# Moving sixteen scoring matmuls of the first token tile beside its expert calls, and a shorter wait for the first gathers

## The chip, the cores and the metric

The kernel runs on one core of a Trainium2 chip. It is one launch, and the metric is the time of that launch on the device in microseconds (us). Each instruction runs on one of the core's engines, each with a queue that it works through in order: TensorE (PE in the profile), VectorE (DVE), ScalarE (ACT), GpSimd (POOL) and SyncE (SP). An engine that waits for a semaphore holds everything behind that wait in its own queue.

## What is computed

The reference is one inference step of a decoder layer. The prompt has 1024 tokens (eight tiles of 128), the samples 32. The change touches only the last stage, the PEER expert mixer:

```python
def one(xt):                                   # xt: one tile of 128 tokens, normalised
    q = (xt @ w_query).reshape(blk, PEER_HEADS, 2, D_KEY // 2)          # 8 heads
    s = jnp.einsum('thcd,cnd->thcn', q, sub_keys)                       # scores against 2 x 128 keys
    s1, i1 = lax.top_k(s[:, :, 0], 16);  s2, i2 = lax.top_k(s[:, :, 1], 16)
    cand = s1[..., :, None] + s2[..., None, :]          # 256 sums a head
    sc, pos = lax.top_k(cand.reshape(blk, PEER_HEADS, 256), 16)
    ...
    g = jax.nn.softmax(sc, axis=-1)
    u = expert_u[idx]
    act = gelu(jnp.einsum('thkd,td->thk', u, xt))
    vv = expert_v[idx]
    return jnp.einsum('thk,thkd->td', g * act, vv)
```

So every token reads 8 x 16 = 128 rows of `expert_u` and of `expert_v`, 1024 floats each.

## The kernel before

The stages `project` and `attend` come first and are the same in both kernels. `experts` is the last stage and the longest. It works through eight prompt tiles of 128 calls each, and a last one for the 32 sample tokens.

**A call.** POOL issues one indirect DMA (a gather, line 2510) that brings one expert row pair (u and v, 8 KB) for each of 128 partitions into one of the eight slots of `ring`, so 1 MB. DVE forms the dot product of u with the token's row (`tensor_tensor_reduce`, line 2628; I call it the dot of call c, with c counted from 0). ACT turns two dots into gelu, coefficient and a diagonal matrix `diag` (lines 2557, 2560, 2566). PE multiplies `diag` into `acc` with the v half of the slot (line 2688), for two calls at once: pair q is calls 2q and 2q+1. The end of pair q sets `v_used` to q+1, and POOL's gather of call c waits for `v_used` of (c-8)//2+1. After pair q, gathers up to call 2q+9 may therefore start, and none beyond.

**The side work.** Beside the calls of a tile k, the front of the next tile runs in small steps: Python generators, one for each engine, advanced one step behind each call (`next(side, None)`). I count steps from 0: on DVE step s stands right behind the dot of call s, on PE and ACT steps 2q and 2q+1 stand behind pair q. `pause(n)` is n empty steps. The generators are `front_tensor`, `front_scalar` and `front_vector`: transposes of the mixed rows into `pt` (`turn`), their copies to `aT` (`take`, half on ACT and half on DVE), the output projection (16 matmuls, line 1737), the residual adds on DVE (line 1825), the norm (ACT square and root, DVE line 1831, which signals `m_ready`), a second `turn` and `take`, the scoring (4 groups of 8 matmuls into `pk[0..3]`, line 1767; a group is a pair of heads, 512 columns), and the search on DVE (`search`, four times 13 steps). Then `copy_rows` on PE, the exponentials and gates on ACT and the index copies on DVE prepare the next tile.

**The start of the stage.** Tile 0 has no tile before it. Its front runs alone. `w_query` is first loaded into the ring's slots (`wqT`) and folded with the keys into `w2` on PE (`fold_queries`, 16 blocks, two in each slot), with copies out of PSUM by ACT and DVE. The first group of heads is scored after the first four blocks (it needs all of them only in its own columns), then blocks 4 to 15 are folded, then tile 0's rows are copied out, then groups 1, 2 and 3 are scored. Only behind that stand the seeding of `acc` (line 2671) and pair 0. Beside tile 0 run `front(1)`, and `rest_vector`, `rest_scalar` and `few_tensor`: the searches of groups 1 to 3 and of the sample tokens. `few_tensor` scores the sample tokens, four narrow matmuls a step (line 1967).

## Time and profile before

| | us |
|---|---|
| median of 3 runs | 3619.85 (3616.92 to 3624.68) |
| the profiled execution, its own time | 3622.24 |
| its span in the profile | 3620.6 |
| PE busy | 2243.5 (62%) |
| DVE busy | 2217.7 (61%) |
| ACT busy | 1178.6 (33%) |
| POOL busy | 1274.6 (35%) |
| chain that ended last: gathers into the ring | 38% of the span |

The times stand on one profiled execution, whose span is 1.6 us shorter than its own time. An engine's busy share says little here: the stages before the experts, which begin at about 784 us, have other limits. In the expert stage the 16 DMA engines are nearly always busy. The rows further down come from that part: the windows show busy time, granted TensorE clock (1.00 is 2.4 GHz, 0.5 is 1.2 GHz) and DMA share in a stretch, the timelines single instructions in order of time, with the idle time of the engine ahead of them in brackets and what ended it.

### The profile page before, as it was taken

Reading aid. Unit: us, or ns where it says so; the run is one execution under the profiler, and the core shown is the slowest. Engines: PE = TensorE matmul, PEld = TensorE weight load, DVE = VectorE, ACT = ScalarE, POOL = GpSimd, SP = SyncE. Lnnn points to the kernel's source line nnn. Section 1 sums busy time; section 2 is a strip of 40 time slices with the busy share of each in tenths; the row PEclk is TensorE's granted clock in tenths of the full one; section 3 lists DMA queues with packets and bytes.
Section 4 is the critical chain, followed back from the end, with each engine's and each line's share of the span. In section 5 each row is a group of like instructions: output and inputs, shape, how many; then the busy total and the mean of one; then the engine's idle time right before and its main releaser. Section 6 shows DMA issues by size and latency. Waiting matters only on the chain.

```text
span 3620.6 us, 33678 instructions
## 1 busy us (share of the span) xinstructions
PE 2243.5 (62%) x9892; PEld 770.6 (21%) x9892; DVE 2217.7 (61%) x5337; ACT 1178.6 (33%) x3713; POOL 1274.6 (35%) x1243
## 2 busy tenths in 40 slices
PE   8999967869563654456355545644563654467775
PEld 3556533435110111011011101100110111012222
DVE  5335334525988558746855875586578557855555
ACT  2122214423433322422242232224222322344444
POOL 0000012301444444444434444444444443434442
PEclk9899978989675766567566757656675766577787
DMA  2211138955999999999999999999999999999997
GB/s 101 72 51 62 55 117 291 367 216 201 415 417 421 420 421 420 414 418 420 415 409 421 419 413 418 421 412 406 422 421 414 410 421 415 411 398 415 417 415 329
DMA packets 216450, 1260.05 MB, mean 348 GB/s; under 512 B 28677, under 2 KB 31450, under 8 KB 80882
## 3 DMA queue, kind: packets, MB, share of 16 engines
q0 software_dynamic: 165008, 1147.82, 77.2%
q1 hardware_dynamic: 46170, 101.78, 7.8%
q10 hardware_dynamic: 5088, 8.30, 0.7%
q8 instruction: 78, 1.28, 0.1%
q14 instruction: 106, 0.87, 0.1%
HBM read 1238.27 MB, written 24.05 MB: 349 GB/s over the span
## 4 chain that ended last, share of the span: by engine, by line
DMA 40%; PE 15%; DVE 8%; issue 7%; ACT 5%; POOL 3%; ACTq 0%; POOLq 0%; DVEq 0%; SPq 0%
DMA ex_ring<-in_expert_uv,ex_idx_cur 38%; PE ex_acc L2688 6%; PE ex_pk L2254 3%; DVE ex_ring L2628 3%; POOL ex_ring L2510 3%; PE ex_pk L1767 2%; ACT ex_diag L2566 2%; ACT ex_coef L2560 2%; DMA ex_ring<-in_expert_uv,ex_idx_few 1%; PE ex_pk L2122 1%; ACT ex_act_out L2557 1%; PE ex_pt L1737 1%; DVE ex_work L1911 1%; DVE ex_work L1904 1%; PE ex_acc L2671 0%
## 5 line engine op out<-in xcount | busy, mean ns | idle before, releaser
L2628 DVE CUSTOM_DVE_ANT_0 ex_ring<-ex_ring,ex_rows 128x1024 f32<-128x1024 f32 x1056 | 1291.4, 1224 | 846.6 <-DMA ex_ring<-in_expert_uv,ex_idx_cur 811.3
L2510 POOL DMA_INDIRECT ex_ring<-in_expert_uv,ex_idx_cur x1024 | 1140.3, 1114 | 1585.6 <-PE ex_acc L2688 1345.4
L2688 PE MATMUL ex_acc<-ex_ring,ex_diag 128*32 128x512 f32 x4096 | 826.5, 894 | 1106.0 <-ACT ex_diag L2566 1105.9
L2557 ACT ACTIVATE ex_act_out<-ex_dots 128x2 f32<-128x2 f32 x528 | 107.3, 203 | 1699.8 <-DVE ex_dots L2628 1688.6
L2688 PEld LDWEIGHTS ex_acc<-ex_ring,ex_diag 128*32 128x32 f32 x4096 | 97.8, 129 | 1770.0 <-ACT ex_diag L2566 1720.4
L2566 ACT ACTIVATE ex_diag<-ex_pick_row,ex_coef 128x32 f32<-128x32 f32 x1056 | 281.9, 314 | 50.5 <-ACT ex_coef L2560 1.5
L2560 ACT ACTIVATE ex_coef<-ex_act_out,ex_gate_cur 128x1 f32<-128x1 f32 x1024 | 245.6, 286 | 16.8
L1767 PE MATMUL ex_pk<-ex_w,ex_aT 128*128 128x512 f32 x512 | 249.8, 630 | 0.0
L340 PE MATMUL pj_bank<-pj_aT,pj_wbuf 128*128 128x512 f32 x512 | 226.8, 598 | 5.1 <-DVE pj_aT L529 5.1
L2254 PE MATMUL ex_pk<-ex_w,ex_aT 128*128 128x512 f32 x256 | 135.0, 674 | 25.9 <-issue 25.9
L1737 PE MATMUL ex_pt<-ex_wo,ex_aT 128*128 128x512 f32 x256 | 130.6, 654 | 9.2 <-DMA ex_wo<-in_w_out 9.2
L1767 PEld LDWEIGHTS ex_pk<-ex_w,ex_aT 128*128 128x128 f32 x512 | 95.8, 199 | 159.6 <-issue 159.5
L340 PEld LDWEIGHTS pj_bank<-pj_aT,pj_wbuf 128*128 128x128 f32 x512 | 96.3, 191 | 122.4 <-issue 117.6
L344 PE MATMUL pj_bank<-pj_wbuf,pj_aT 128*128 128x512 f32 x256 | 115.3, 606 | 0.0
L2628 DVE DVE_READ_ACCUMULATOR2_ANT ex_dots<- 128x1 f32 x1056 | 86.8, 82 | 0.0
L1412 ACT ACTIVATE at_s<-at_s,at_mn 128x128 f32<-128x128 f32 (+7 forms) x64 | 49.1, 769 | 97.7 <-DVE at_mn L1311 92.8
L2254 PEld LDWEIGHTS ex_pk<-ex_w,ex_aT 128*128 128x128 f32 x256 | 51.3, 212 | 113.4 <-issue 113.4
L1737 PEld LDWEIGHTS ex_pt<-ex_wo,ex_aT 128*128 128x128 f32 x256 | 50.2, 209 | 95.0 <-issue 95.0
L1207 POOL DMA_DIRECT2D at_ring<-in_cache_kT x64 | 35.0, 546 | 96.6 <-issue 95.4
L2122 PE MATMUL ex_pk<-ex_m,ex_ident 128*32 128x512 f32 x448 | 67.3, 755 | 2.8 <-ACT ex_rows L2145 2.8
L2557 ACT ACT_TABLE_LOAD x50 | 64.2, 1283 | 5.7 <-DVE ex_dots L2628 4.9
L1207 POOL DMA_DIRECT2D at_ring<-in_cache_v x64 | 35.0, 546 | 85.5 <-issue 77.6
(422 smaller groups left out, 2517.6 us busy)
## 6 DMA issues: line engine op xcount, KB each, us to landing
at_ring<-in_cache_kT POOLq DMA_DIRECT2D x64, 256.0 KB, 7.0
at_ring<-in_cache_kT SPq DMA_DIRECT2D x64, 256.0 KB, 8.4
at_ring<-in_cache_v SPq DMA_DIRECT2D x64, 256.0 KB, 8.9
at_ring<-in_cache_v POOLq DMA_DIRECT2D x64, 256.0 KB, 6.1
ex_ring<-in_expert_uv,ex_idx_cur POOLq DMA_INDIRECT x1024, 13.4
pj_wbuf<-in_w_in SPq DMA_DIRECT2D x6, 2048.0 KB, 9.9
ex_ring<-in_w_queryT SPq DMA_DIRECT2D x4, 2048.0 KB, 16.4
pj_aT<-in_xT_all SPq DMA_DIRECT2D x4, 1024.0 KB, 12.1
```

Source lines behind the costliest of these rows:

```text
L340: mm = pe.matmul(out[:], w[:, k, i * P:(i + 1) * P], aT[:, k, half * 512:(half + 1) * 512], start=(k == 0), stop=(k == KT - 1))
L344: mm = pe.matmul(out[:], aT[:, k, tile(i)], w[:, k, :], start=(k == 0), stop=(k == KT - 1))
L1737: mm = pe.matmul(pt[n][:], aT[:, c, :], wo[:, c, n * 512:(n + 1) * 512], start=(c == 0), stop=(c == KT - 1))
L1767: mm = pe.matmul(pk[n][:].rearrange("p j n -> p (j n)"), aT[:, c, :], w2[:, c, n * 512:(n + 1) * 512], start=(c == 0), stop=(c == KT - 1))
L2122: mm = pe.matmul(bank[quarter(q), :], ident[:, quarter(j)], m[:, n * 512:(n + 1) * 512], start=True, stop=True, tile_position=(0, q * SUB))
L2254: mm = pe.matmul(pk[half][0:n].rearrange("p j n -> p (j n)"), aT[:, c, 0:n], wg[:, c, half * 512:(half + 1) * 512], start=(c == 0), stop=( ...
L2510: pool.indirect_dma_start(ring[:, c % RING, :], None, t["expert_uv"], bass.IndirectOffsetOnAxis((idx_cur[k % 2] if k < LAST else idx_few)[ ...
L2557: act.activation(act_out[:, half, :], dots[:, half, :], ACT.Gelu).then_inc(gelu_done, 1)
L2560: act.activation(coef[:, half, p:p + 1], act_out[:, half, p:p + 1], ACT.Copy, scale=(gate_cur[k % 2] if k < LAST else gate_few)[:, i + p:i ...
L2566: ins = act.activation(diag[:, half, p, :], pick_row[:], ACT.Copy, scale=coef[:, half, p:p + 1])
L2628: dve.tensor_tensor_reduce(out=u, in0=u, in1=rows[:, j, :], scale=1.0, scalar=0.0, op0=ALU.mult, op1=ALU.add, accum_out=dots[:, q % HALVES ...
L2688: mm = pe.matmul(acc[n][quarter(j), :], diag[:, q % HALVES, p, :], ring[:, c % RING, D + n * 512:D + (n + 1) * 512], start=False, stop=las ...
```

## The change

It makes three edits.

1. Tile 0's groups 2 and 3 (its last four heads) are no longer scored ahead of pair 0. They are the first eight steps of `front_tensor(pe, 1)`, two matmuls a step, in place of four empty steps. `few_tensor` gets 16 empty steps ahead of it.
2. The pauses of the three fronts of tile 1 are set anew. Those of the later tiles stay.
3. POOL no longer waits, ahead of its first gather, for the copy of the last folded block. Each of the first eight gathers waits for the fold of the two blocks that it overwrites.

```diff
+        def score(pe, n, each):
+            for c in range(KT):
+                mm = pe.matmul(pk[n][:].rearrange("p j n -> p (j n)"), aT[:, c, :], w2[:, c, n * 512:(n + 1) * 512],
+                               start=(c == 0), stop=(c == KT - 1))
+                if c == KT - 1:
+                    mm.then_inc(scored, 1)
+                if c % each == each - 1:
+                    yield
...
-            yield from pause(4)
+            if k == 1:
+                for n in range(2, 4):
+                    yield from score(pe, n, 2)
+            else:
+                yield from pause(4)
             pe.wait_ge(x_in, 32 * (k + 1))
             turn()
...
-            yield from pause(18)
+            yield from pause(18 if k != 1 else 13)
             pe.wait_ge(m_ready, k + 1)
             turn()
...
+            if k == 0:
+                yield from score(pe, 0, 1)
+                fold_queries(pe, 4, 2 * PH)
+                fold_out(pe, 2 * PH - 2)
+                fold_out(pe, 2 * PH - 1)
+                copy_rows(pe, 0, range(GRP))
+                yield from score(pe, 1, 1)
+                return
             for n in range(4):
...
-            yield from pause(48)
+            yield from pause(48 if k != 1 else 44)
             pe.wait_ge(ranked, PAIRS * (k + 1))
             copy_rows(pe, k, (0, 1))
...
         def front_scalar(act, k):
...
-            yield from pause(8)
+            yield from pause(8 if k != 1 else 20)
             take(2 * k + 1)
...
-            yield from pause(12)
+            yield from pause(12 if k != 1 else 10)
             take(2 * k + 2)
...
-            yield from pause(71)
+            yield from pause(71 if k != 1 else 62)
...
         def front_vector(dve, k, v):
...
-            yield from pause(10)
+            yield from pause(10 if k != 1 else 22)
             take(2 * k + 1)
...
-            yield from pause(6)
+            yield from pause(6 if k != 1 else 2)
             dve.wait_ge(rooted, k + 1)
...
-            yield from pause(14)
+            yield from pause(14 if k != 1 else 13)
             for n in range(PAIRS):
...
         def few_tensor(pe):
+            yield from pause(2 * KT)
             pe.wait_ge(ranked, 1)
...
                 pool.iota(iota_i, pattern=[[1, TOPK]], base=0, channel_multiplier=0).then_inc(iota_up, 1)
-                fold_out(pool, 2 * PH - 1)
                 for k in range(TILES):
...
                         if c >= RING:
                             pool.wait_ge(v_used, (c - RING) // PAIR + 1)
+                        else:
+                            pool.wait_ge(folded, 2 * (c + 1))
```

The steps of tile 1's front, counted from 0 as above, come out like this:

| what | before | now | waits for |
|---|---|---|---|
| PE, first `turn` | 4 | 8 | the tile's rows from DMA |
| ACT / DVE, first `take` | 8 / 10 | 20 / 22 | first `turn` |
| PE, output projection begins | 12 | 16 | both first `take`s |
| DVE, residual adds | 24, 28 | 36, 40 | projection |
| ACT, square and root | 30 | 42 | both adds |
| DVE, norm (`m_ready`) | 38 | 46 | root |
| PE, second `turn` | 40 | 39 | norm |
| ACT / DVE, second `take` | 42 / 46 | 52 / 54 | second `turn` |
| PE, scoring begins | 48 | 47 | both second `take`s |
| DVE, four searches; last scores ranked | 60; 107 | 67; 114 | scoring |
| PE, `copy_rows` | 116 | 111 | last scores ranked |
| DVE, `negated` and index copies begin | 112 | 119 | |
| ACT, exponentials | 113 | 114 | `negated` |

On PE, at the start of the expert calls of tile 0, the order of before is this (L1767 is scoring, L2671 the seeding of `acc`, L2688 the matmuls of a pair, L1967 the sample tokens' scoring, L1722 the transposes of `turn`):

```order
L1767 MATMUL ex_pk<-ex_w,ex_aT 128x512 x24
L2671 MATMUL ex_acc<-ex_h,ex_ident 128x512
L2671 MATMUL ex_acc<-ex_h,ex_ident 64x512 x2
L2688 MATMUL ex_acc<-ex_ring,ex_diag 32x512 x4
L1967 MATMUL ex_pk<-ex_w,ex_few_T 32x512 x8
```

Now the same place reads as follows (L1722 is scoring here, L2688 the seeding, L2705 a pair, L1732 `turn`, L1751 the output projection):

```order
L1722 MATMUL ex_pk<-ex_w,ex_aT 128x512 x8
L2688 MATMUL ex_acc<-ex_h,ex_ident 128x512
L2688 MATMUL ex_acc<-ex_h,ex_ident 64x512 x2
L2705 MATMUL ex_acc<-ex_ring,ex_diag 32x512 x4
L1722 MATMUL ex_pk<-ex_w,ex_aT 128x512 x4
```

The 24 scoring matmuls ahead of the seeding have become 8, and the other 16 follow the pairs 0 to 3 by fours.

On DVE, the norm that PE's second `turn` waits for stands behind the dot of call 38 before, beside the index copies of group 3 (L2628 with 128x1024 is a dot):

```order
L2628 ISA ex_ring,ex_dots<-ex_ring,ex_rows 128x1024
L2628 ISA ex_dots 128x1
L1829 RECIPROCAL ex_rs<-ex_rs 128x1
L1831 SCALAR_TENSOR_TENSOR ex_m<-ex_h,ex_rs,ex_g 128x1024
L2008 CAST ex_idx_cur<-ex_idx_f 32x8 x8
```

Now it stands behind the dot of call 46, in the middle of the sample tokens' search (L2645 is a dot):

```order
L2645 ISA ex_ring,ex_dots<-ex_ring,ex_rows 128x1024
L2645 ISA ex_dots 128x1
L1844 RECIPROCAL ex_rs<-ex_rs 128x1
L1846 SCALAR_TENSOR_TENSOR ex_m<-ex_h,ex_rs,ex_g 128x1024
L1902 MAX ex_best<-ex_less 128x8
```

It moved back by eight dots, while PE's wait for it moved forward by one step.

## Rows read from the trace of the kernel before

**Rows 1.** Windows of four stretches: us, busy of each engine, TensorE clock, DMA share, GB/s.

```profile
core 0: us, PE busy (x) PEld busy (x) DVE busy (x) ACT busy (x) POOL busy (x), PEclk, DMA share, GB/s
861.00:893.00 32.00, 31.69 (x138) 12.68 (x142) 21.56 (x73) 14.05 (x47) 8.23 (x9) 1.00 0.71 284
893.00:1010.00 117.00, 61.27 (x288) 14.76 (x280) 108.24 (x344) 49.75 (x177) 58.36 (x48) 0.66 1.00 411
1010.00:1040.00 30.00, 29.49 (x99) 9.68 (x100) 20.36 (x49) 11.02 (x38) 15.33 (x14) 0.89 1.01 418
1040.00:1190.00 150.00, 67.17 (x295) 10.66 (x293) 126.80 (x371) 48.41 (x178) 67.24 (x59) 0.59 1.01 421
```

**Rows 2.** Timeline of PE at the stage's start: start, duration, work (two records a matmul).

```profile
868.32 20.87 PE L1767 MATMUL ex_pk<-ex_w,ex_aT 128*128 128x512 f32 x48
889.02 2.03 PE L2671 MATMUL ex_acc<-ex_h,ex_ident 128*128 128x512 f32 x6
890.98 1.06 PE L2688 MATMUL ex_acc<-ex_ring,ex_diag 128*32 128x512 f32 x8
891.86 1.90 PE L1967 MATMUL ex_pk<-ex_w,ex_few_T 128*32 128x512 f32 x16
```

**Rows 3.** Timeline of POOL: the gathers of call 0 and of call 8.

```profile
861.49 1.00 POOL L2510 DMA_INDIRECT ex_ring<-in_expert_uv,ex_idx_cur  x1 [77.70 <-ACT ex_w L2532]
892.35 0.94 POOL L2510 DMA_INDIRECT ex_ring<-in_expert_uv,ex_idx_cur  x1 [21.14 <-PE ex_acc L2688]
```

**Rows 4.** Timeline of DVE: dots of calls 0 and 8, and tile 1's first `take`.

```profile
869.05 1.23 DVE L2628 CUSTOM_DVE_ANT_0 ex_ring<-ex_ring,ex_rows 128x1024 f32<-128x1024 f32 x1
...
898.71 1.29 DVE L2628 CUSTOM_DVE_ANT_0 ex_ring<-ex_ring,ex_rows 128x1024 f32<-128x1024 f32 x1 [5.59 <-DMA ex_ring<-in_expert_uv,ex_idx_cur]
...
905.29 0.68 DVE L1817 COPY ex_aT<-ex_pt 128x512 f32<-128x512 f32 x1
```

**Rows 5.** ACT at the start: gelu of pair 0 after its table load, its `diag`.

```profile
877.61 1.28 ACT L2557 ACT_TABLE_LOAD   x1 [4.88 <-DVE ex_dots L2628]
...
879.65 0.53 ACT L2566 ACTIVATE ex_diag<-ex_pick_row,ex_coef 128x32 f32<-128x32 f32 x2
```

**Rows 6.** All gathers of the prompt tiles: us from issue to landing.

```profile
DMA to landing us min/median/max: 5.6/13.4/24.8
```

**Rows 7.** Timeline of DVE: dots of calls 22, 26, 34, 46, 48 and 56, and the norm.

```profile
935.83 1.22 DVE L2628 CUSTOM_DVE_ANT_0 ex_ring<-ex_ring,ex_rows 128x1024 f32<-128x1024 f32 x1
...
947.43 1.23 DVE L2628 CUSTOM_DVE_ANT_0 ex_ring<-ex_ring,ex_rows 128x1024 f32<-128x1024 f32 x1
...
967.12 1.21 DVE L2628 CUSTOM_DVE_ANT_0 ex_ring<-ex_ring,ex_rows 128x1024 f32<-128x1024 f32 x1
...
979.53 1.28 DVE L1831 SCALAR_TENSOR_TENSOR ex_m<-ex_h,ex_rs,ex_g 128x1024 f32<-128x1024 f32 x1
...
998.31 1.22 DVE L2628 CUSTOM_DVE_ANT_0 ex_ring<-ex_ring,ex_rows 128x1024 f32<-128x1024 f32 x1
...
1005.37 1.22 DVE L2628 CUSTOM_DVE_ANT_0 ex_ring<-ex_ring,ex_rows 128x1024 f32<-128x1024 f32 x1
...
1020.32 1.23 DVE L2628 CUSTOM_DVE_ANT_0 ex_ring<-ex_ring,ex_rows 128x1024 f32<-128x1024 f32 x1 [1.25 <-DMA ex_ring<-in_expert_uv,ex_idx_cur]
```

**Rows 8.** Timeline of PE: three side matmuls at two clocks, `turn`, and one pair.

```profile
917.76 4.55 PE L1737 MATMUL ex_pt<-ex_wo,ex_aT 128*128 128x512 f32 x6
...
962.03 1.94 PE L2688 MATMUL ex_acc<-ex_ring,ex_diag 128*32 128x512 f32 x8 [3.33 <-ACT ex_diag L2566]
...
992.09 1.97 PE L1722 MATMUL ex_pt<-ex_ident,ex_m 128*128 128x128 f32 x8
...
1012.37 5.03 PE L1767 MATMUL ex_pk<-ex_w,ex_aT 128*128 128x512 f32 x6
...
1018.33 2.84 PE L1767 MATMUL ex_pk<-ex_w,ex_aT 128*128 128x512 f32 x6
```

**Rows 9.** Timeline of ACT at the end of tile 0: a table load among tile 1's exponentials.

```profile
1172.50 1.28 ACT L1801 ACT_TABLE_LOAD   x1
```

More of the change, by code:

```diff
@@ L1772, in front_tensor @@
                         yield
-            if k == 0:
-                return
-            yield from pause(48)
+            yield from pause(48 if k != 1 else 44)
             pe.wait_ge(ranked, PAIRS * (k + 1))
```

5 lines of the change are left out of this document (removed).

## The prediction

> **What bounds the kernel now.** I read the windows first, to see which resource is full in which stretch, then the timelines of PE, POOL and DVE at the start of the expert stage, then DVE's dots one by one.
>
> The windows show a DMA share of 1.00 or 1.01 from 893 us on, and 0.71 before it [rows 1]. A gather is 1 MB, so at the 421 GB/s of the steady stretch it takes 1.05 MB / 421 GB/s = 2.49 us, and a tile of 128 calls at least 319 us. From about call 55 on, DVE waits for DMA in every call (the dot of call 56 came after 1.25 us of idling) [rows 7]. So wherever the gathers flow, they are the limit. What an edit is worth is then the DMA time that it wins or wastes, unless DVE is late for another reason.
>
> Between calls 8 and 50 DVE is that reason: 108.24 us busy of 117 [rows 1], since it makes the dots and tile 0's remaining searches together. There it runs a little behind the gathers.
>
> Before that there is one hole. Gather 8 was issued at 892.35, after 21.14 us in which POOL waited for PE [rows 3]. PE was scoring 24 matmuls for 20.87 us and seeding for 2.03, so pair 0 began at 890.98 [rows 2], though its `diag` was ready at 879.65 + 0.53 = 880.2 [rows 5]. DVE idled 5.59 us for call 8 [rows 4]. The change aims at this hole.
>
> **The head of the stage: a gain.** Sixteen of 24 matmuls leave the path. Eight take 20.87 / 3 = 7.0 us and end at 875.3; DVE's first search of group 1 is released as before. Seeding ends at 877.3. Pair 0 starts with its `diag` at 880.2, 10.8 us earlier than at 890.98, and gather 8 goes out at 892.35 - 10.8 = 881.6. It landed 898.71 - 892.35 = 6.36 us after issue [rows 3, 4], so it would land at 888. DVE has finished the previous call's side work at 898.71 - 5.59 = 893.1 and starts there: 5.6 us are won, and DVE is the limit again. Four scoring matmuls behind each of pairs 0 to 3 cost 4 x 0.95 = 3.8 us (2.84 us for three [rows 8]), with the pair 4.9 us. DVE's two calls take about 5.3 us, so this lies beside DVE's work.
>
> The new wait of POOL frees the first gather about 4 us earlier than 861.49 [rows 3]. The dot of call 0 waited for the copied rows, not for it, and its place at 869.05 [rows 4] stays. I cost this edit at nothing. With the old hole it would cover nothing either, since gathers 0 to 7 had landed long before.
>
> The first `take` on DVE, 0.68 us behind call 10 [rows 4], leaves the busy part for now. So call 22 stands at 935.83 - 5.6 - 0.6 = 929.6 [rows 7].
>
> **The new steps: waits that reach around the ring.** This is the larger part. Score yields once for two matmuls, so 16 matmuls are 8 steps, and PE's front moves by +4, while ACT's and DVE's move by +12. The table in the section on the change shows where a step on PE now stands ahead of the step on DVE that it waits for: 16 against 22, 39 against 46, 47 against 54. Before, none did (12 against 10, 40 against 38, 48 against 46). A PE that waits in its own queue finishes no pair, and after pair q only gathers up to call 2q+9 may run.
>
> So: blocked behind pair 8, gathers up to 25 run while DVE must reach call 22: three are left in flight. Behind pair 19: up to 47, DVE must reach 46: one left. Behind pair 23: up to 55, DVE must reach 54: one left. The restart is: PE's side step, a pair, 0.3 us to POOL, 6.4 us to landing. PE is cold after such a wait: three matmuls took 4.55 and 5.03 us after idling against 2.84 in a busy stretch, a lone pair 1.94 [rows 8]. The remaining gathers cover 2.5 us each.
>
> Wait A (`take`, step 16). DVE's dot of 22 and `take` end at 931.4. PE then does three projection matmuls, 4.55, and two sample steps, 1.90 [rows 2], and pair 9, 1.06 [rows 2], so 938.9; gather 26 goes at 939.2 and lands at 945.5. Left alone, DVE would be at call 26 by 929.6 + 11.6 + 0.6 (its `take`) - 0.6 (an add that moved away) = 941.2. PE goes on at 2.84 + 1.90 + 1.06 = 5.8 us a pair for pairs 10 and 11, slower than DVE's 5.3, and the gathers come in pairs 6.4 us later. Followed call by call with DVE's own intervals (967.12 - 947.43 = 19.7 us for calls 26 to 34 [rows 7], less one add), the line closes at call 34: 969.1 against 967.12. The 6.2 us won are gone, and 2 more.
>
> Wait B (`m_ready`, step 39). Calls 34 to 46 took 31.2 us [rows 7]; with two adds in and the norm (0.14 + 1.28) out, 31.0. Call 46 is at 1000.1, its dot ends at 1001.3, the norm at 1002.7. PE: `turn` 1.97, pair 20 1.94 [rows 8], so gather 48 goes at 1006.9 and lands at 1013.2. Before, call 48 was at 1005.37 [rows 7]: 7.8 us late. The ring is empty then, and calls 48 to 54 come at the DMA's 2.49 us, while before some gathers stood ready and DVE caught up. Call 54 is at 1028.1.
>
> Wait C (second `take`, step 47). Dot and `take` of call 54 end at 1029.9. PE: three scoring matmuls 5.03, pair 24 1.06, gather 56 at 1036.2, landing at 1042.6. Before: 1020.32 [rows 7]. So the kernel is **22.3 us late at call 56**, and since the DMA is full from there to the tile's end [rows 1], nothing gives it back.
>
> Wait D (tile end). PE's `copy_rows` waits behind pair 55 (gathers to 119) for the ranking behind call 114: five gathers cover 12.5 us, restart about 13: nothing. ACT's exponentials wait behind pair 57 (gathers to 123) for `negated` behind call 119: four gathers cover 10. ACT restarts with two table loads of 1.28 [rows 9], four exponentials and the gates of a pair, about 5 us, then a pair and a gather, 8.6: some 13.5 to 14 against the 12.4 to which call 124's dot end lies off. With the gates' wait behind pair 60 I put 2.5 us here, 0 to 6.
>
> **Sum**, against the profiled execution: -5.6 (hole), -0.6 (moved `take`), A +8.2, B +5.8 net at call 48, C and the refilling +14.5, D +2.5, which is +24.8. The profiled execution took 3622.24 of its own, 2.4 above the median; the difference carries over to the median: 3619.85 + 24.8 = **3644.6 us**.
>
> The Trainium skill, page "DMA: Bandwidth & Descriptors", section "Anatomy of one DMA — SWDGE (gpsimd) path", puts a DMA issued by GpSimd at about 2.0 us plus its bytes over 436 GB/s. For 1 MB that is an estimate of 4.4 us from that page, against 6.36 us from issue to landing here [rows 3, 4]. By the page each of the three restarts would be 2 us shorter, and the sum about 6 us smaller, some 3639; no gather of the trace landed in less than 5.6 [rows 6], so the measurement decides.
>
> **Bounds.** A restart may find a quicker landing (5.6 us, the shortest [rows 6]) and PE at the full clock (2.84 for 4.55 and 5.03, 1.06 for 1.94). That takes 0.8 x 3 + 1.7 + 0.9 + 2.2 = 7 us off, and D at 0 another 2.5: +15. The other way, the scoring behind pairs 0 to 3 may run at the low clock (5.03 / 3 x 4 = 6.7 us a pair more, beyond DVE's pace), which makes call 14 late by 1 to 2 us; restarts may take 1 us longer in the DMA queue, and D may be 6: +33.
>
> **Rivals.**
> (1) *The ring covers the waits.* If gathers already in flight last until the restarted ones land, only the head's gain is left: -5.6 to -10.8 (the whole 10.8 where DMA and not DVE sets the pace), 3609 to 3614. For it: the gathers' median of 13.4 us from issue to landing [rows 6] shows a deep queue in the steady stretch. The point from which it decides is how many gathers stay behind the call waited for: with four or more (10 us) a restart of about 11 us is nearly hidden, as at D. Against it: B and C leave one. This would end faster than before.
> (2) *Only one of B and C bites.* The two drained rings lie eight calls apart. If PE's clock stays high and C finds the ring fuller than I think, C costs some 5 instead of 14: +10 to +15, 3630 to 3635. For it: nothing more than that the figures come from separate rows. Against it: DVE at 54 needs gather 54, and 55 is the last that may run, whatever the pace was.
> (3) *More than the sum.* Later fronts inherit a shift, the tile change (where gathers share the DMA with row loads) falls worse: +33 to +42, 3653 to 3662.
>
> **How the numbers follow.** The forecast with its own bounds (+15 to +33, 3635 to 3653) 0.66; rival 2 0.14; rival 3 0.12; rival 1 0.05; the rest, between +7 and -5, 0.03. The range that leaves out about 2 in 10 goes from rival 2's lower middle to the start of rival 3: 3631 to 3655. A measurement of this kernel can tell 0.2%, 7.2 us, from no change. Slower by more than that: 0.66 + 0.14 + 0.12 = 0.92. Faster by more: part of rival 1, 0.03. Within: 0.05.
>
> **What would show it.** In the profile after: pair 0 near 880 and gather 8 near 882; no 5.6 us of idling ahead of call 8. Then PE idle for about 10 us ahead of the output projection, for about 14 us ahead of the second `turn` and 17 ahead of tile 1's first scoring matmul, each released by DVE; POOL waiting for PE right after; DVE idle for DMA some 8 us at call 48 and some 10 at call 56; a DMA share clearly under 1 between 925 and 1045. From call 60 to 110 the same 2.49 us a call, some 22 us later. I am wrong if PE's idle spells are there but DVE does not idle at 48 and 56, or if the head wins more than 6 us.

## The result, and the profile after

| | before | after |
|---|---|---|
| median | 3622.26 us (4 runs, 3616.92 to 3625.82) | 3644.86 us (4 runs, 3644.29 to 3650.17) |
| ratio, 95% interval | | 1.0063 [1.0051, 1.0076] |
| profiled execution | 3622.24 us, span 3620.6 | 3645.09 us, span 3643.4 |

The change makes the kernel 22.6 us slower, and the prediction of 3644.6 us holds. Whether its steps hold is a question to the trace. All starts below are compared by one measure: the start of DVE's dot of call c, counted from the dot of call 0, minus the same in the kernel before. The stage itself begins at different times from one execution to the next (call 0 at 864.00 here, 869.05 in [rows 4], 863.5 to 872.9 over the profiles of this study, with the same code ahead of it in most of them), and counting from call 0 takes that out.

| call | 8 | 22 | 26 | 34 | 46 | 48 | 56 | 64 | 100 | 114 | 128 | 136 | 143 |
|---|---|---|---|---|---|---|---|---|---|---|---|---|---|
| after, us later | -5.7 | -6.4 | -1.6 | +5.0 | +4.4 | +10.2 | +24.0 | +24.9 | +23.1 | +24.0 | +27.6 | +28.2 | +28.5 |

So 5.7 us are won, then time is lost in steps: some 11 between calls 22 and 34, 5.8 between 46 and 48, 13.8 between 48 and 56, and 4 at the end of the tile. The windows (us, busy of each engine, granted clock, DMA share, GB/s) show the same from the resource that sets the pace:

```profile
856.00:888.00 32.00, 28.82 (x128) 10.33 (x129) 21.60 (x74) 14.00 (x47) 10.78 (x11) 0.95 0.95 378
...
925.00:1045.00 120.00, 63.55 (x279) 17.60 (x280) 83.12 (x248) 43.64 (x152) 41.79 (x36) 0.71 0.75 298
1045.00:1200.00 155.00, 74.90 (x314) 14.21 (x312) 129.19 (x373) 35.76 (x147) 67.16 (x62) 0.63 1.00 416
```

The DMA share at the start, 0.71 in [rows 1], is now 0.95 (32 us each, beginning 8 us ahead of the dot of call 0). Between 925 and 1045 it is 0.75, where the kernel before has 1.01:

```profile
925.00:1045.00 120.00, 73.34 (x273) 19.50 (x272) 107.53 (x330) 52.45 (x189) 60.39 (x49) 0.70 1.01 413
```

A quarter of 120 us of DMA time is 30 us. From 1045 to 1200 it is full again, and what was lost stays lost.

PE, where before the stage had 24 matmuls ahead of pair 0 [rows 2] (start, duration, work, two records a matmul; the seeding, pair 0, then four scoring matmuls behind each of pairs 0 and 1):

```profile
863.26 7.13 PE L1722 MATMUL ex_pk<-ex_w,ex_aT 128*128 128x512 f32 x16
870.23 2.03 PE L2688 MATMUL ex_acc<-ex_h,ex_ident 128*128 128x512 f32 x6
...
875.18 1.30 PE L2705 MATMUL ex_acc<-ex_ring,ex_diag 128*32 128x512 f32 x8 [2.92 <-ACT ex_diag L2583]
876.42 5.11 PE L1722 MATMUL ex_pk<-ex_w,ex_aT 128*128 128x512 f32 x8
...
882.45 3.70 PE L1722 MATMUL ex_pk<-ex_w,ex_aT 128*128 128x512 f32 x8
```

Eight matmuls take 7.13 us (the sum had 7.0), and pair 0 is released by its `diag`. Further on PE waits three times, ahead of the projection (A), the second `turn` (B) and the scoring (C). The brackets give the idle time and what ended it:

```profile
926.41 3.75 PE L1751 MATMUL ex_pt<-ex_wo,ex_aT 128*128 128x512 f32 x4 [9.80 <-DVE ex_aT L1832]
...
1000.35 1.97 PE L1732 MATMUL ex_pt<-ex_ident,ex_m 128*128 128x128 f32 x8 [14.09 <-DVE ex_m L1846]
...
1028.19 3.75 PE L1784 MATMUL ex_pk<-ex_w,ex_aT 128*128 128x512 f32 x4 [20.68 <-issue]
```

The last one is put down to "issue", since PE waits there for two semaphores. What ended just before is DVE's copy of half of `aT`, behind the dot of call 54:

```profile
1026.26 1.23 DVE L2645 CUSTOM_DVE_ANT_0 ex_ring<-ex_ring,ex_rows 128x1024 f32<-128x1024 f32 x1 [1.25 <-DMA ex_ring<-in_expert_uv,ex_idx_cur]
1027.41 0.08 DVE L2645 DVE_READ_ACCUMULATOR2_ANT ex_dots<- 128x1 f32 x1
1027.41 0.69 DVE L1832 COPY ex_aT<-ex_pt 128x512 f32<-128x512 f32 x1
```

POOL, the gathers of calls 0, 8, 26, 48 and 56 (the first two answer [rows 3]):

```profile
852.88 1.00 POOL L2527 DMA_INDIRECT ex_ring<-in_expert_uv,ex_idx_cur  x1 [75.04 <-DVE ex_idx_cur L2024]
...
876.77 0.94 POOL L2527 DMA_INDIRECT ex_ring<-in_expert_uv,ex_idx_cur  x1 [14.16 <-PE ex_acc L2705]
...
934.55 0.94 POOL L2527 DMA_INDIRECT ex_ring<-in_expert_uv,ex_idx_cur  x1 [14.56 <-PE ex_acc L2705]
...
1004.48 1.33 POOL L2527 DMA_INDIRECT ex_ring<-in_expert_uv,ex_idx_cur  x1 [14.13 <-PE ex_acc L2705]
...
1033.73 0.93 POOL L2527 DMA_INDIRECT ex_ring<-in_expert_uv,ex_idx_cur  x1 [17.85 <-PE ex_acc L2705]
```

And DVE at those calls, 26, 48 and 56:

```profile
940.82 1.23 DVE L2645 CUSTOM_DVE_ANT_0 ex_ring<-ex_ring,ex_rows 128x1024 f32<-128x1024 f32 x1 [4.93 <-DMA ex_ring<-in_expert_uv,ex_idx_cur]
...
1010.57 1.23 DVE L2645 CUSTOM_DVE_ANT_0 ex_ring<-ex_ring,ex_rows 128x1024 f32<-128x1024 f32 x1 [4.97 <-DMA ex_ring<-in_expert_uv,ex_idx_cur]
...
1039.29 1.23 DVE L2645 CUSTOM_DVE_ANT_0 ex_ring<-ex_ring,ex_rows 128x1024 f32<-128x1024 f32 x1 [9.36 <-DMA ex_ring<-in_expert_uv,ex_idx_cur]
```

This is one chain read on three engines: PE stands in its own queue, POOL stands behind PE, DVE uses up what is in the ring and then stands behind the transfer, 5.6 to 6.3 us after POOL's issue (934.55 to 940.82, 1004.48 to 1010.57, 1033.73 to 1039.29).

At the end of the tile PE waits ahead of `copy_rows`:

```profile
1188.30 6.11 PE L2138 MATMUL ex_pk<-ex_m,ex_ident 128*32 128x512 f32 x32 [4.82 <-DVE ex_best L1903]
```

ACT waits ahead of the exponentials (its first row there is a table load, as in [rows 9]):

```profile
1200.97 1.28 ACT L1816 ACT_TABLE_LOAD   x1 [9.52 <-DVE ex_neg L1856]
```

And POOL behind the one, behind the other, and ahead of the first gather of tile 1:

```profile
1195.58 0.94 POOL L2527 DMA_INDIRECT ex_ring<-in_expert_uv,ex_idx_cur  x1 [9.62 <-PE ex_acc L2705]
...
1208.48 0.93 POOL L2527 DMA_INDIRECT ex_ring<-in_expert_uv,ex_idx_cur  x1 [8.13 <-PE ex_acc L2705]
...
1216.87 0.94 POOL L2527 DMA_INDIRECT ex_ring<-in_expert_uv,ex_idx_cur  x1 [0.95 <-DVE ex_idx_cur L1859]
```

The last row is the gather of call 128, the first of tile 1. It waits for the index copies, which the prediction did not list among the waits. Here that holds POOL for 0.95 us only, since everything ahead of it was late too. It comes up again below.

### The profile page after: what moved, and what is told of

The parts are those of the page before. It is cut to its first block, busy times and chain, and to the rows that moved or that the text cites. A ratio compares the mean times of both kernels' runs of the same rounds, so it can differ in the third digit from the quotient of the medians.

```text
span 3643.4 us, 33676 instructions
## 1 busy us (share of the span) xinstructions
PE 2232.3 (61%) x9892; PEld 765.5 (21%) x9892; DVE 2218.0 (61%) x5337; ACT 1175.8 (32%) x3711; POOL 1269.1 (35%) x1243
## 4 chain that ended last, share of the span: by engine, by line
DMA 39%; PE 15%; DVE 8%; issue 7%; ACT 6%; POOL 3%; ACTq 0%; POOLq 0%; DVEq 0%; SPq 0%
DMA ex_ring<-in_expert_uv,ex_idx_cur 37%; PE ex_acc L2705 6%; PE ex_pk L2270 4%; POOL ex_ring L2527 3%; DVE ex_ring L2645 3%; ACT ex_diag L2583 2%; ACT ex_coef L2577 2%; PE ex_pt L1751 1%; DMA ex_ring<-in_expert_uv,ex_idx_few 1%; PE ex_pk L2138 1%; ACT ex_act_out L2574 1%; DVE ex_work L1919 1%; DVE ex_work L1926 1%; PE ex_pk L1784 1%; PE ex_acc L2688 1%
## 5 line engine op out<-in xcount | busy, mean ns | idle before, releaser
L2645 DVE CUSTOM_DVE_ANT_0 ex_ring<-ex_ring,ex_rows 128x1024 f32<-128x1024 f32 x1056 | 1291.0, 1224 | 871.5 <-DMA ex_ring<-in_expert_uv,ex_idx_cur 837.0
L2705 PE MATMUL ex_acc<-ex_ring,ex_diag 128*32 128x512 f32 x4096 | 816.2, 885 | 1084.6 <-ACT ex_diag L2583 1084.6
L2705 PEld LDWEIGHTS ex_acc<-ex_ring,ex_diag 128*32 128x32 f32 x4096 | 97.6, 128 | 1738.3 <-ACT ex_diag L2583 1679.5
L1784 PE MATMUL ex_pk<-ex_w,ex_aT 128*128 128x512 f32 x448 | 222.3, 635 | 20.7 <-issue 20.7
L2270 PE MATMUL ex_pk<-ex_w,ex_aT 128*128 128x512 f32 x256 | 132.4, 662 | 25.7 <-issue 25.7
L1751 PE MATMUL ex_pt<-ex_wo,ex_aT 128*128 128x512 f32 x256 | 133.0, 661 | 18.9 <-DVE ex_aT L1832 9.8
L1784 PEld LDWEIGHTS ex_pk<-ex_w,ex_aT 128*128 128x128 f32 x448 | 83.5, 200 | 165.3 <-issue 165.3
L2645 DVE DVE_READ_ACCUMULATOR2_ANT ex_dots<- 128x1 f32 x1056 | 86.6, 82 | 0.0
L1732 PE MATMUL ex_pt<-ex_ident,ex_m 128*128 128x128 f32 x128 | 29.2, 403 | 74.4 <-DMA ex_h<-in_x_all 60.3
L2270 PEld LDWEIGHTS ex_pk<-ex_w,ex_aT 128*128 128x128 f32 x256 | 50.3, 208 | 111.9 <-issue 111.9
L1751 PEld LDWEIGHTS ex_pt<-ex_wo,ex_aT 128*128 128x128 f32 x256 | 50.1, 209 | 106.5 <-issue 106.5
## 6 DMA issues: line engine op xcount, KB each, us to landing
ex_ring<-in_expert_uv,ex_idx_cur POOLq DMA_INDIRECT x1024, 13.5
pj_wbuf<-in_w_in SPq DMA_DIRECT2D x6, 2048.0 KB, 10.1
```

The lines of the kernel that those rows point to most:

```text
L1751: mm = pe.matmul(pt[n][:], aT[:, c, :], wo[:, c, n * 512:(n + 1) * 512], start=(c == 0), stop=(c == KT - 1))
L1784: mm = pe.matmul(pk[n][:].rearrange("p j n -> p (j n)"), aT[:, c, :], w2[:, c, n * 512:(n + 1) * 512], start=(c == 0), stop=(c == KT - 1))
L2270: mm = pe.matmul(pk[half][0:n].rearrange("p j n -> p (j n)"), aT[:, c, 0:n], wg[:, c, half * 512:(half + 1) * 512], start=(c == 0), stop=( ...
L2645: dve.tensor_tensor_reduce(out=u, in0=u, in1=rows[:, j, :], scale=1.0, scalar=0.0, op0=ALU.mult, op1=ALU.add, accum_out=dots[:, q % HALVES ...
L2705: mm = pe.matmul(acc[n][quarter(j), :], diag[:, q % HALVES, p, :], ring[:, c % RING, D + n * 512:D + (n + 1) * 512], start=False, stop=las ...
```

## The experiments

Theory: the early scoring wins 5.7 us, and the new steps lose the rest, because PE waits in its own queue for a DVE step that only few gathers in flight can cover. Rivals: the scoring beside the calls costs by itself (PE is too busy there), POOL's changed wait costs, or the loss hangs on something other than the number of gathers left. All diffs are against the changed kernel, but for the two named. The texts set off by a bar were written before each run. They call the kernel with the old steps e1_old_steps, those with PE's steps 8 and 2 later e3_pe_8_later and e5_pe_2_later.

This table gives the dots of all runs in the measure of above, in us, and the times. "Before" of a row is the median of the runs of the kernel before beside it.

| kernel | 8 | 22 | 34 | 46 | 48 | 56 | 64 | 114 | 128 | 136 | median | before | ratio, 95% |
|---|---|---|---|---|---|---|---|---|---|---|---|---|---|
| after | -5.7 | -6.4 | 5.0 | 4.4 | 10.2 | 24.0 | 24.9 | 24.0 | 27.6 | 28.2 | 3644.86 | 3622.26 | 1.0063 [1.0051, 1.0076] |
| old steps | -5.7 | -6.0 | -2.4 | -2.4 | -2.4 | -2.3 | -2.7 | -3.1 | -3.2 | -3.1 | 3614.93 | 3621.01 | 0.9982 [0.9973, 0.9991] |
| gather wait only | -0.4 | 0.0 | 0.0 | -0.2 | -0.2 | 0.9 | 0.1 | 0.2 | 0.1 | 0.2 | 3621.60 | 3621.01 | 1.0003 [0.9994, 1.0012] |
| PE 8 later | -5.7 | -6.6 | 5.5 | 4.9 | 5.7 | 6.3 | 5.1 | 5.5 | 11.7 | 9.6 | 3630.30 | 3621.01 | 1.0017 [1.0008, 1.0027] |
| one a call | -5.7 | -6.6 | -7.4 | -8.1 | -7.3 | -7.1 | -8.2 | -8.1 | -2.2 | -1.0 | 3614.93 | 3621.01 | 0.9986 [0.9977, 0.9995] |
| PE 2 later | -5.7 | -6.4 | 4.3 | 3.7 | 4.6 | 10.1 | 13.5 | 13.0 | 18.4 | 16.3 | 3638.64 | 3623.05 | 1.0045 [1.0030, 1.0061] |
| PE 4 later | -5.7 | -7.2 | 4.7 | 4.2 | 4.9 | 6.2 | 6.5 | 6.5 | 11.8 | 10.2 | 3629.52 | 3623.05 | 1.0019 [1.0010, 1.0029] |
| early take | -5.7 | -5.7 | -3.9 | -4.5 | 1.3 | 15.0 | 15.7 | 15.2 | 18.8 | 19.4 | 3639.40 | 3623.05 | 1.0045 [1.0030, 1.0061] |
| old steps, few 26 | -5.7 | -5.8 | -5.5 | -5.8 | -5.8 | -5.2 | -6.4 | -7.0 | -7.9 | -7.0 | 3618.40 | 3623.05 | 0.9982 [0.9972, 0.9992] |
| exp 118 | -5.7 | | 5.1 | | 10.1 | 24.3 | 25.0 | 24.4 | 28.7 | 26.9 | 3646.59 | 3622.44 | 1.0068 [1.0052, 1.0084] |
| exp 118, rows 115 | -5.7 | | 4.3 | | 9.4 | 23.4 | 24.5 | 23.8 | 27.7 | 26.1 | 3645.54 | 3622.44 | 1.0067 [1.0052, 1.0083] |
| one a call, exp 118 | -5.7 | | -7.4 | | -7.3 | -7.7 | -7.5 | -7.6 | -2.8 | -3.8 | 3614.67 | 3622.44 | 0.9979 [0.9971, 0.9988] |
| one a call, idx 121 | -5.7 | | -7.5 | | -7.5 | -8.1 | -8.0 | -8.5 | -7.2 | -9.4 | 3613.77 | 3619.56 | 0.9979 [0.9970, 0.9988] |

### The early scoring with the old steps

```diff
 def front_tensor(pe, k):
...
-            yield from pause(18 if k != 1 else 13)
+            yield from pause(18 if k != 1 else 14)
...
-            yield from pause(48 if k != 1 else 44)
+            yield from pause(48)
 def front_scalar(act, k):
...
-            yield from pause(8 if k != 1 else 20)
+            yield from pause(8 if k != 1 else 12)
...
-            yield from pause(22)
+            yield from pause(22 if k != 1 else 18)
...
-            yield from pause(12 if k != 1 else 10)
+            yield from pause(12)
...
-            yield from pause(71 if k != 1 else 62)
+            yield from pause(71)
 def front_vector(dve, k, v):
...
-            yield from pause(10 if k != 1 else 22)
+            yield from pause(10 if k != 1 else 13)
...
-            yield from pause(14)
+            yield from pause(14 if k != 1 else 11)
...
-            yield from pause(6 if k != 1 else 2)
+            yield from pause(6)
...
-            yield from pause(14 if k != 1 else 13)
+            yield from pause(14)
```

> The changed kernel with the early scoring kept and only the steps of tile 1's front put back: takes on ACT and DVE at steps 12 and 13, and from the residual adds on the same steps as in the kernel before (adds 24 and 28, norm 38, second turn 40, second take 42 and 46, scoring 48, row copies 116, exponentials 113). Theory (the loss is PE and ACT waiting at their place in the queue while the ring runs dry): no wait A to D is left, the head's gain stays. Call 8 starts 5.7 us earlier than before counted from call 0, the next tile 6 to 11 us earlier, and the time is 3611 to 3617. Rival (the loss is PE's extra work beside the calls, scoring at a lower clock): still slower than before, 3630 or more, because all 16 matmuls are still beside the calls.

Measured: 3614.93 us, 0.9982 [0.9973, 0.9991]. With the scoring still beside the calls and the steps back, the loss is gone, and the kernel is a little faster than the one before. So the steps are the cause, not the scoring beside the calls. The next tile, however, begins only 3.2 us earlier, not the 6 to 11 expected: between calls 22 and 34 3.6 us are lost here too (-6.0 to -2.4), although PE waits for no side step. PE's pairs show where (five of them, with three projection matmuls and two sample steps between):

```profile
927.48 1.04 PE L2705 MATMUL ex_acc<-ex_ring,ex_diag 128*32 128x512 f32 x8
933.30 1.04 PE L2705 MATMUL ex_acc<-ex_ring,ex_diag 128*32 128x512 f32 x8
939.98 1.04 PE L2705 MATMUL ex_acc<-ex_ring,ex_diag 128*32 128x512 f32 x8
945.80 1.04 PE L2705 MATMUL ex_acc<-ex_ring,ex_diag 128*32 128x512 f32 x8
949.54 1.06 PE L2705 MATMUL ex_acc<-ex_ring,ex_diag 128*32 128x512 f32 x8
```

The first four come 5.8 to 6.7 us apart, against 2 x 2.49 of DMA. The run that moves the sample scoring away, further down, tests this.

### The gathers' wait alone

The kernel before, with the third edit of the change:

```diff
                 pool.iota(iota_i, pattern=[[1, TOPK]], base=0, channel_multiplier=0).then_inc(iota_up, 1)
-                fold_out(pool, 2 * PH - 1)
...
                             pool.wait_ge(v_used, (c - RING) // PAIR + 1)
+                        else:
+                            pool.wait_ge(folded, 2 * (c + 1))
```

> The kernel before with POOL's wait changed alone, as in the changed kernel. Theory: gather 0 is issued about 3.6 us earlier, but the dot of call 0 waits for the copied rows and gather 8 for pair 0, so nothing moves: 3622, within 0.1%. Rival (gathers started earlier collide with the fold and its copies, or land early enough to help): the dot of call 0 moves by more than 1 us, the time by 3 or more.

Measured: 3621.60 us, 1.0003 [0.9994, 1.0012]. The edit is worth nothing, in either direction.

### PE's late steps moved behind DVE's

Three kernels move PE's second `turn` and its scoring, and nothing else, by 8, 2 and 4 steps. They change how many gathers may run beyond the DVE step that PE waits for (wait C): all, three, five, where the changed kernel has one. Here is the first; the others have 15 and 42, and 17 and 40, in place of 21 and 36.

```diff
-            yield from pause(18 if k != 1 else 13)
+            yield from pause(18 if k != 1 else 21)
...
-            yield from pause(48 if k != 1 else 44)
+            yield from pause(48 if k != 1 else 36)
```

> The changed kernel with eight more empty steps on PE ahead of the second turn and eight fewer ahead of the row copies: second turn at step 47 (DVE's norm at 46), scoring at 55 (DVE's take at 54), row copies at 111 as in the changed kernel. Theory: waits B and C vanish, A and D stay. Calls 46 to 56 lose nothing; the changed kernel lost 19.6 us there against the kernel before, so the time is 3645 - 19.6 = 3625, range 3621 to 3629. Rival (the loss comes from work, not from waits): 3640 or more.

> The changed kernel with PE's second turn and tile 1's scoring two steps (one pair) later, at steps 41 and 49, the norm and the take on DVE still at 46 and 54, row copies still at 111. PE is then held behind pairs 20 and 24: gathers up to 49 and 57 may run, three stay in flight behind the call waited for, where the changed kernel leaves one. Theory (a wait costs its restart less 2.49 us for each gather still in flight): the two waits cost 18.2 us with one left (24.0 - 4.4 from call 46 to 56, less the 1.4 that e3_pe_8_later lost there without waits), so 18.2 - 2 x 2 x 2.49 = 8 with three: call 56 at +14 against the kernel before counted from call 0, time about 3635. Rival (any PE wait on DVE costs its own length): 3641 or more, as the wait on PE is only some 5 us shorter.

> As e5_pe_2_later with four steps (two pairs) later: second turn at 43, scoring at 51, held behind pairs 21 and 25, five gathers left in flight (12.4 us), against a restart of some 11 to 13 us. Theory: the waits are still on PE (some 5 us before the turn), but cost 0 to 2 us: call 56 at +6 to +8, time 3626 to 3631, near the 3630 of e3_pe_8_later. Rival (cost by the wait's own length): some 10 us above it.

Measured: 3630.30, 3638.64 and 3629.52 us; the ratios stand in the table. PE's second `turn` and first scoring matmuls, first in the kernel with 2 steps:

```profile
1008.56 1.97 PE L1732 MATMUL ex_pt<-ex_ident,ex_m 128*128 128x128 f32 x8 [9.34 <-DVE ex_m L1846]
...
1031.27 3.75 PE L1784 MATMUL ex_pk<-ex_w,ex_aT 128*128 128x512 f32 x4 [10.39 <-issue]
```

then in the one with 4, where the second row names the copy of `aT` on ACT:

```profile
1001.84 1.97 PE L1732 MATMUL ex_pt<-ex_ident,ex_m 128*128 128x128 f32 x8 [4.04 <-DVE ex_m L1846]
...
1021.22 3.78 PE L1784 MATMUL ex_pk<-ex_w,ex_aT 128*128 128x512 f32 x4 [3.20 <-ACT ex_aT L1798]
```

| gathers left beyond the step waited for | PE idle at B, at C, us | lost from call 46 to 64, us |
|---|---|---|
| one (the changed kernel) | 14.1, 20.7 | 20.5 |
| three (2 steps later) | 9.3, 10.4 | 9.8 |
| five (4 steps later) | 4.0, 3.2 | 2.3 |
| no wait (8 steps later) | none | 0.2 |

The loss falls with each gather left and is nearly zero with five, although PE still waits: from one to three it falls by 10.7 us, 2.7 for each gather at each of the two waits, and from three to five by 7.5, 1.9 each, against the 2.49 us that a gather takes. So a short wait on PE is nearly free while enough gathers are left. The idle time shrinks along with the gathers left, and these kernels alone don't part the two; but if a wait cost its own length, the two would cost 34.8, 19.7 and 7.2 us, and 20.5, 9.8 and 2.3 were lost.

Call 56 came out at +10.1 and +6.2 in the kernels with 2 and 4 steps (+14 and +6 to +8 were expected), and the first of them was at +13.5 by call 64. Its time is 3.6 us above the expected 3635; that of the kernel with 4 steps is within its range. The kernel with 8 steps came out 1 us above its range of 3621 to 3629. By the dots it leads the changed kernel by 18.5 us at call 114 and 18.6 at 136, near the 19.6 expected; by the medians it is 14.6. The end of the tile doesn't explain that, since it costs both kernels about the same (4.1 and 4.2 us from 114 to 136; 3.3 and 3.7 with 2 and 4 steps). The difference between dots and medians stays open; it is taken up under the sum, further down. But all four lose more at the end of the tile than the 2.5 us of the sum, and that is the subject of the last four runs.

### Wait A taken away

```diff
 def front_scalar(act, k):
...
-            yield from pause(8 if k != 1 else 20)
+            yield from pause(8 if k != 1 else 12)
...
-            yield from pause(22)
+            yield from pause(22 if k != 1 else 30)
 def front_vector(dve, k, v):
...
-            yield from pause(10 if k != 1 else 22)
+            yield from pause(10 if k != 1 else 13)
...
-            yield from pause(14)
+            yield from pause(14 if k != 1 else 23)
```

> The changed kernel with the first takes alone put early, ACT at step 12 and DVE at 13 in place of 20 and 22; adds, norm, second take and all else as in the changed kernel. Wait A vanishes, B, C and D stay. Theory: A cost 11.4 us (the dots went from -6.4 at call 22 to +5.0 at call 34), but some of it is PE's 5.8 us a pair under projection and sample scoring, which e1_old_steps shows as 3.6 us without any wait. So 8 us come back, call 34 at -3 and the time 3637. Rival (B empties the ring anyway, so what A cost before is lost in B): 3644, no change.

Measured: 3639.40 us, 1.0045 [1.0030, 1.0061]. Call 34 is at -3.9 instead of +5.0, 8.9 us better, and the later calls stay 9 us better. PE's rows at B and C are nearly the same as in the changed kernel:

```profile
997.74 1.97 PE L1732 MATMUL ex_pt<-ex_ident,ex_m 128*128 128x128 f32 x8 [14.07 <-DVE ex_m L1846]
...
1026.05 3.75 PE L1784 MATMUL ex_pk<-ex_w,ex_aT 128*128 128x512 f32 x4 [21.45 <-issue]
```

So wait A costs 8.9 us, and the waits' prices add up, since none repairs what an earlier one lost. The median moved by less, 5.5 us; its interval and that of the changed kernel, each 0.12 to 0.16% wide to either side, leave room for 9.

### Sample scoring moved off the projection

The kernel with the old steps, and the sample tokens' scoring behind call 26 instead of 16, where the projection is nearly through. The diff is against the kernel with the old steps.

```diff
         def few_tensor(pe):
-            yield from pause(2 * KT)
+            yield from pause(26)
             pe.wait_ge(ranked, 1)
```

> e1_old_steps with the sample tokens' scoring at steps 26 to 33, behind the output projection, in place of 16 to 23 beside it. PE's pairs in the projection then take 2.84 + 1.06 = 3.9 us, below DVE's 5.3, in place of 5.8 and more. Theory: the 3.6 us that e1_old_steps lost from call 8 to call 34 stay won: call 34 at -6, the next tile at -6 to -8, time 3609 to 3612, about 3 us below e1_old_steps. Rival (DMA or DVE sets call 34 there): within 1 us of e1_old_steps.

Measured: the 3.6 us between calls 22 and 34 shrink to 0.3, and the lead at call 64 and beyond is 6.4 to 7.9 us, against 2.7 to 3.2. In the times this isn't to be seen: both ratios are 0.9982, and the median of 3618.40 us lies well above the 3609 to 3612 expected. The profile answers the question on the mechanism (PE with both kinds of side work in one pair is what is slow there), the timing doesn't confirm its worth.

### One scoring matmul a call

```diff
-                    yield from score(pe, n, 2)
+                    yield from score(pe, n, 1)
```

This moves all of PE's front of tile 1 back by eight steps, so that PE never stands ahead of DVE's step. ACT's and DVE's steps stay where the change put them.

> The changed kernel with one scoring matmul a step in place of two, 16 steps on PE: second turn at 47, scoring at 55, projection at 24, row copies at 119, exponentials still at 114 against DVE's 119. Theory: A, B and C vanish, D stays with about 4.6 us, the head's gain of 5.7 stays; 3616 to 3623. Rival (the side work beside the first calls is what costs): PE has the same 16 matmuls beside calls, so 3640 or more.

Measured: 3614.93 us, 0.9986 [0.9977, 0.9995], a little better than expected. The two kernels, 30 us apart, differ in one number of the source. Up to call 123 it is 8.1 us ahead of the kernel before, and then it loses 7.1 by call 136, where 4.6 were expected. ACT's row at that place:

```profile
1168.33 1.28 ACT L1816 ACT_TABLE_LOAD   x1 [9.50 <-DVE ex_neg L1856]
```

### The end of the tile

First ACT's exponentials four steps later, then PE's `copy_rows` as well:

```diff
-            yield from pause(71 if k != 1 else 62)
+            yield from pause(71 if k != 1 else 66)
```

> The changed kernel with one number altered: ACT's exponentials for tile 1 at step 118 instead of 114, so behind pair 59, with eight gathers beyond call 119. In the changed kernel ACT idled 9.52 us there for negated and the dots came 4.2 us later, counted from call 114 to call 136. Theory (that loss is ACT's wait): call 136 against call 114 goes from +4.2 to about +1, the sum to some 3641 us (3639 to 3643). Rival (PE's wait of 4.82 us for the last ranking, at step 111, is the one that costs, or the index copies, which are now complete only behind call 124 and release gather 128 with three gathers left): the loss stays at 4, 3644 to 3645.

```diff
-            yield from pause(71 if k != 1 else 62)
+            yield from pause(71 if k != 1 else 66)
...
-            yield from pause(48 if k != 1 else 44)
+            yield from pause(48)
```

> As the kernel before it in this study, and PE's copy_rows of tile 1 at step 115 instead of 111, one step behind the last ranking at 114. Theory: neither PE nor ACT waits at the tile's end, and no more than 0 to 0.5 us is lost between calls 114 and 136, 3640 us (3638 to 3642). Rival (index copies complete only behind call 124): 3 to 4 us are still lost with both waits gone, 3644, and POOL's gather 128 is released by the index copies.

Measured: 3646.59 and 3645.54 us, neither distinguishable from the changed kernel. From call 114 to 136 they lose 2.5 and 2.3 us instead of 4.2. That is between the theory and its rival, and the single calls tell the two apart: up to call 127 nothing is lost (24.4 at 114, 24.9 at 127; 23.8 and 23.8), and at call 128 both are 3.8 and 3.9 us later at once. Part of it comes back by 136, since the kernel before has a hole of its own at the tile change (6.22 us from the dot of call 127 to that of 128). POOL's row for the gather of call 128, with the exponentials moved alone:

```profile
1219.66 0.93 POOL L2527 DMA_INDIRECT ex_ring<-in_expert_uv,ex_idx_cur  x1 [8.27 <-DVE ex_idx_cur L1859]
```

and here with both:

```profile
1216.04 0.93 POOL L2527 DMA_INDIRECT ex_ring<-in_expert_uv,ex_idx_cur  x1 [9.22 <-DVE ex_idx_cur L1859]
```

With the one wait gone, the next one is there: the index copies, now complete behind call 124, with the gathers of 125 to 127 left.

### The same with one matmul a call, and with the index copies earlier

```diff
-                    yield from score(pe, n, 2)
+                    yield from score(pe, n, 1)
...
-            yield from pause(71 if k != 1 else 62)
+            yield from pause(71 if k != 1 else 66)
```

> The changed kernel with the early scoring at one matmul a call instead of two (all of PE's front steps from the first turn on move back by 8) and ACT's exponentials at step 118. One matmul a call alone stood 8.1 us ahead of the kernel before up to call 123 and lost 7.1 of them by call 136, with 9.50 us of ACT idling for negated. Theory (that loss is ACT's wait): some 6 to 8 us stay, 3609 us (3607 to 3612), 0.997 of the kernel before. Rival (the index copies behind call 124 hold gather 128): 3 to 5 us are lost all the same, 3613 to 3615.

Measured: 3614.67 us, 0.9979 [0.9971, 0.9988]. 3.8 us are lost from 114 to 136 instead of 7.1. Up to call 127 it is nothing, then 4.9 at call 128, where POOL's row reads:

```profile
1191.34 0.94 POOL L2527 DMA_INDIRECT ex_ring<-in_expert_uv,ex_idx_cur  x1 [7.97 <-DVE ex_idx_cur L1859]
```

The rival was right for what is left. The last kernel takes that wait away too:

```diff
-                    yield from score(pe, n, 2)
+                    yield from score(pe, n, 1)
...
-            yield from pause(71 if k != 1 else 62)
+            yield from pause(71 if k != 1 else 63)
...
-            yield from pause(14 if k != 1 else 13)
+            yield from pause(14 if k != 1 else 8)
```

> The changed kernel with the early scoring at one matmul a call, DVE's four searches of tile 1 five steps earlier (62 instead of 67, so negated at 114 and the index copies complete behind call 121 instead of 124) and ACT's exponentials at 115. No engine waits for another at the tile's end, and gather 128 has six gathers ahead of it instead of three. Theory (what one matmul a call lost at the tile's end, 7.1 us, and 3.8 with the late exponentials alone, was first ACT's wait and then POOL's for the index copies): call 128 stays within 1 us of call 114's lead, some -8 us, and the kernel takes some 3613 us, 0.9975 of the kernel before or less. Rival (a tile change gives up a lead of that size whatever stands there, since the ring of the kernel before is fuller there): 3 to 5 us are lost again between calls 122 and 136, 3617 to 3618, and POOL shows no wait for the index copies.

Measured: 3613.77 us, 0.9979 [0.9970, 0.9988]. The lead is 8.5 us at call 114, 9.3 at 127, 7.2 at 128 and 9.4 at 136. POOL's gather of call 128 (the first of these rows) is no longer released by the index copies, but by PE, like those around it:

```profile
1184.44 1.35 POOL L2527 DMA_INDIRECT ex_ring<-in_expert_uv,ex_idx_cur  x1 [3.55 <-PE ex_acc L2705]
1186.09 0.93 POOL L2527 DMA_INDIRECT ex_ring<-in_expert_uv,ex_idx_cur  x1 [0.30 <-issue]
1188.15 0.94 POOL L2527 DMA_INDIRECT ex_ring<-in_expert_uv,ex_idx_cur  x1 [1.12 <-PE ex_acc L2705]
```

Call 128 stays within 1.3 us of call 114's lead, where 1 was expected, and the lead is back by call 136. So a tile change doesn't give up a lead of itself. This version is the best by dots and has the lowest median, 5.8 us under the kernel before beside it and some 31 under the changed one. Its ratio is the same as that of the version ahead of it, 0.9979, and its interval overlaps those of the other two variants with one matmul a call, so the times don't confirm what the index copies were worth.

## Why the prediction was right, step by step

**The head: right.** Predicted -5.6, measured -5.7 at call 8, in every kernel with the early scoring. Pair 0 came 11.2 us after call 0 (875.18 - 864.00), against 21.9 (890.98 - 869.05) [rows 2, 4], so 10.8 earlier, as worked out. The four scoring matmuls behind pair 0 ran at 5.11 us, those behind pairs 1 to 3 at 3.70. The gather's wait was costed at nothing and was worth nothing.

**Wait A: right in kind, the term mis-sized.** Predicted 8.2 from call 22 to call 34, measured 11.4. PE's idling was about the 10 us expected (9.80), and up to call 26 the step holds: the dot stands 1.6 us ahead of before, where the sum gave 1.9. The missing 3 us lie beyond call 26. I let PE's pace of 5.8 us a pair hold for pairs 10 and 11 and took DVE's 5.3 beside it as the pace lost against. The slow pace lasts three pair-to-pair intervals, one of them 6.7 us, and the old steps, with no wait, lose 3.6 us there. Wait A by itself is 8.9, by the run without it.

**Wait B: right.** Predicted 5.8 at call 48 (6.0 against call 46, by the places given there), measured 5.8 against call 46; PE idle 14.09 for "about 14". One sign was off: DVE idled 4.97 us for call 48, not some 8, since it had call 47 and side work to do in the meantime.

**Wait C and the refilling: right.** Predicted 14.5, measured 13.8 to call 56; PE idle 20.68 for 17: pairs 20 to 23 were through 5.2 us after `turn` (1002.32 to 1028.19 - 20.68 = 1007.51), sooner than I had put it, and DVE idled 9.36 for "some 10". Idling that begins earlier costs no more, since it ends with DVE's copy of `aT` in either case. The restart was a little cheaper than costed: the step holds two scoring matmuls (3.75 us), not the three that I priced at 5.03, and from POOL's issue to the dot it took 5.56 us, not 6.36. Together with the head, A to C gave 22.3 us at call 56, measured 24.0.

**Wait D: the weakest step.** Predicted 2.5, measured 4.2 from call 114 to call 136 (4.5 to 143). ACT's wait by itself was nearly right: the dots lose 3.1 us from call 114 to call 127. `copy_rows` was right too: PE idled 4.82 us for it and POOL 9.62, but it costs next to nothing (0.5 us from call 114 to call 127 with ACT's wait gone), and it doesn't make ACT's wait dearer, since the kernel with one matmul a call, where PE doesn't wait for the ranking, loses 2.9 us over the same calls. What was missing is a third wait, POOL's own for the index copies ahead of gather 128, that I never listed, although the table of steps had the copies begin at 119. It costs little in the changed kernel, since the gathers ahead of it are late as well. Where they aren't, call 128 comes 3.8 to 4.9 us later, and 2.0 to 3.9 are left of that at call 136. The other 1.1 us up to call 136 lie at the tile change, and no run takes them apart. The range for D, 0 to 6, held all of it.

**The sum: right in part by luck.** The time forecast, 3644.6 us, is 0.3 off, but it is a difference of 24.8 on a median before of 3619.85. Measured is a difference of 22.6 on a median of 3622.26, and the two errors cancel. By the dots the stage lost 28.5 us up to call 143, which is 3.7 more than the sum. The spans differ by 22.8. Of the 5.7 us between the two figures, 5.05 are the start of the stage in these two profiles (864.00 against 869.05), and 1.4 came back by the last dot of the stage; 0.8 were lost again behind it. The start varies by 9 us between profiles and is no effect of the change. Over all the kernels the medians stand lower against before than the dots at call 143 say, by 2 us on the mean, from 5.9 lower (the changed kernel) to 2.8 higher. One profile of the kernel before is not enough to tell why, and I leave that open.

**The rivals.** That the ring covers the waits (rival 1) is false with one and three gathers left and nearly true with five (the kernel with PE's steps 4 later loses 2.3 us): its deciding point, about four, lies between the three and the five of these runs, and the changed kernel is on the other side of it. That only one of B and C bites (rival 2) is refuted by 5.8 and 13.8 us in one trace. Rival 3's +33 to +42 is reached neither by the dots (+28.5 at call 143) nor by the time (+22.6).

**The restart's price.** From POOL's issue to the dot it took 6.3, 6.1 and 5.6 us at the three restarts, with the DMA engines idle before (a share of 0.00 to 0.02 in windows of 4 us just ahead), where the sum had 6.4. The Trainium skill, page "DMA: Bandwidth & Descriptors", section "Anatomy of one DMA — SWDGE (gpsimd) path", has about 2.0 us plus the bytes over 436 GB/s, which makes an estimate of 4.4 us for 1 MB. The trace does not agree; the three rows lie 1.2 to 1.9 us above it.

## What to carry to other kernels

Where two engines step side work through their own queues beside a shared ring, put the consumer's step behind the producer's, or count the transfers that may still start while it waits: what is lost is about the restart's time minus what the ones left cover (here a restart, from the end of the dot waited for to the start of the dot released, took 11.7 us at B, 11.8 at C and 13.1 at the end of the tile, and each gather left covers 2.5 us). When a whole group of steps is shifted, list every wait that crosses from one engine to another, those of the queue that issues the transfers first of all, and compare each with the last transfer that can start without it. Work that is taken off a critical head is won only if the steps around it keep their order, each consumer's behind its producer's. Both ways of keeping it gave 3614.93 us here: the old steps put back, and the same matmuls spread over twice as many steps, so that PE's own steps came behind the others again.
